# First projection from the normed input from page six on, nineteen pages in high and low halves, shift shared with ScalarE

**Profile.** How to read it: one execution, slowest core, us unless ns; L and a number is a source line. 1 busy time by engine, 2 the same in 40 slices (tenths; PEclk the granted TensorE clock), 3 DMA queues, 4 the chain that set the end, 5 groups by cost and what they waited for, 6 DMA issues and landing times.

```text
span 1410.2 us, 22241 instructions
## 1 busy us (share of the span) xinstructions
PE 1279.7 (91%) x8716; PEld 905.3 (64%) x8716; DVE 834.4 (59%) x1898; ACT 625.3 (44%) x1451; POOL 585.9 (42%) x390
## 2 busy tenths in 40 slices
PE   7999999999999999999999999999777878777786
PEld 6888897989999999997897544444222323222222
DVE  3865201455557873477446866667776666677754
ACT  4210232556566665553454444444443444444433
POOL 1100022514878888740044454444434443343341
PEclk9999999999999999999999999999999999999999
DMA  6332322334545555542369999999999999999995
GB/s 241 120 109 90 107 91 72 108 105 136 194 163 187 181 187 195 165 135 91 136 231 400 393 414 420 422 420 422 421 422 420 423 421 422 422 421 422 421 423 234
DMA packets 67652, 381.06 MB, mean 270 GB/s; under 512 B 7520, under 2 KB 7648, under 8 KB 34528
## 3 DMA queue, kind: packets, MB, share of 16 engines
q0 software_dynamic: 36864, 268.45, 45.9%
q1 hardware_dynamic: 29808, 107.49, 22.8%
q10 hardware_dynamic: 880, 3.76, 0.7%
HBM read 378.63 MB, written 1.05 MB: 269 GB/s over the span
## 4 chain that ended last, share of the span: by engine, by line
PE 61%; DMA 26%; DVE 5%; ACT 5%; issue 2%; POOL 1%; DVEq 0%; POOLq 0%; ACTq 0%
DMA arena_block<-in_experts,arena_block 25%; PE bank L429 25%; PE bank L1039 11%; PE bank L465 4%; PE bank L981 3%; PE bank L483 3%; DVE arena_block L2262 2%; PE bank L427 2%; PE bank L447 2%; PE bank L853 1%; PE bank L516 1%; ACT arena_block L1541 1%; PE bank L542 1%; ACT arena_block L1539 1%; POOL w_lo L2320 1%
## 5 line engine op out<-in xcount | busy, mean ns | idle before, releaser
L1039 PE MATMUL bank<-arena_block 128*128 128x512 f32 x1024 | 494.1, 618 | 102.3 <-ACT arena_block L1541 102.1
L1039 PEld LDWEIGHTS bank<-arena_block 128*128 128x128 f32 x1024 | 183.2, 192 | 399.8 <-ACT arena_block L1541 244.6
L2262 DVE SCALAR_TENSOR_TENSOR arena_block<-arena_block 128x1024 f32<-128x1024 f32 x256 | 313.4, 1225 | 198.9 <-DMA arena_block<-in_experts,arena_block 198.2
L2338 POOL DMA_INDIRECT arena_block<-in_experts,arena_block x256 | 273.6, 1069 | 376.4 <-PE bank L1039 347.4
L2320 POOL TENSOR_TENSOR w_lo<-ring,w_hi 128x1024 fp32r<-128x1024 f32 x108 | 262.3, 2449 | 184.3 <-ACT w_hi L1107 183.9
L1535 ACT ACTIVATE arena_block<-arena_block 128x1 f32<-128x1 f32 x256 | 51.6, 202 | 304.7 <-DVE arena_block L2262 304.4
L1107 ACT ACTIVATE w_hi<-ring 128x1024 fp32r<-128x1024 f32 x116 | 122.0, 1053 | 60.6 <-PE bank L465 28.8
L429 PE MATMUL bank<-arena_mix,ring 128*128 128x256 f32 x480 | 110.9, 388 | 0.0
L429 PE MATMUL bank<-x_hi,w_hi 128*128 128x256 f32 x384 | 109.2, 285 | 1.6 <-POOL w_lo L2320 1.5
L429 PE MATMUL bank<-x_lo,w_hi 128*128 128x256 f32 x384 | 108.7, 283 | 0.0
L429 PE MATMUL bank<-x_hi,w_lo 128*128 128x256 f32 x384 | 108.7, 283 | 0.0
(11 more groups left out here) (512 smaller groups left out, 2246.1 us busy)
## 6 DMA issues: line engine op xcount, KB each, us to landing
ring<-in_pages SPq DMA_DIRECT2D x189, 512.0 KB, 3.8
late<-in_pages SPq DMA_DIRECT2D x11, 512.0 KB, 6.1
arena_block<-in_experts,arena_block POOLq DMA_INDIRECT x256, 15.3
x_res<-in_xT SPq DMA_DIRECT2D x2, 512.0 KB, 6.0
arena_mix<-in_memT ACTq DMA_DIRECT2D x1, 1024.0 KB, 10.0
arena_block<-in_subkT ACTq DMA_DIRECT2D x1, 1024.0 KB, 4.8
out_tok<-arena_block SPq DMA_DIRECT2D x4, 256.0 KB, 4.7
const<-in_const ACTq DMA_DIRECT2D x1, 974.5 KB, 6.6
```

Of the source, the lines that this page charges most:

```text
L1039: last = mm(bank[2 * tt + j][:, :], diag[:, slot, :], uv[slot][:, D + j * 512:D + (j + 1) * 512], start=False, stop=stop)
L2262: stt(uv[s][:, 0:D], uv[s][:, 0:D], 1.0, htok[:, tt, :], ALU.mult, ALU.mult, accum_out=e_act[:, s:s + 1])\
L2338: nc.gpsimd.indirect_dma_start(out=uv[slot], out_offset=None, in_=A["experts"], in_offset=bass.IndirectOffsetOnAxis(ap=eidx[:, tt, m:m + 1 ...
```

**Starting point.**

| what | value |
|---|---|
| time, median of 3 (lowest to highest) | 1409.09 us (1407.11 to 1410.02) |
| the profiled execution: its time, its span | 1412.02 us, 1410.2 us |
| busy over the span: TensorE, VectorE, ScalarE, GpSimd | 91%, 59%, 44%, 42% |
| busy 40 to 80 us (of 40): TensorE, VectorE, ScalarE, GpSimd | 40.00, 36.02, 8.81, 6.30 us |
| busy 80 to 140 us (of 60): TensorE, VectorE, ScalarE, GpSimd | 59.74, 33.39, 4.62, 0.00 us |
| busy 140 to 200 us (of 60): TensorE, VectorE, ScalarE, GpSimd | 59.02, 10.55, 17.40, 4.71 us |
| granted TensorE clock, 20 to 40, then 40 to 200 us | 0.91, 1.00 |
| VectorE's memset of `DT` | 1.76 us at 41.53 us |
| TensorE's first page, sixth page, eighth page | begin at 8.64, 32.29, 42.23 us |
| TensorE's last page of `in_a` | begins at 130.57 us |

**Computes.**

```python
def rms_norm(x, g):
    return x * rsqrt(mean(x * x, -1) + 1e-6) * g
def token_shift(p, mu):                       # only the first 14 column tiles
    prev = pad(p, one token)[:, :-1]
    return p + (prev - p) * mu
h = rms_norm(x, norm1_g)
proj = h @ w_in                               # r, k, v, decay/iclr/gate inputs, sb q/k, memory q, ...
p = token_shift(proj[:, :1792], mu)
a = sigmoid(a0 + al @ a2)
w = -softplus(-(w0 + tanh(wl) @ w2)) - 0.5;  decay = exp(-exp(w))
kk = k * k_k;  kk = kk / max(sqrt(sum(kk * kk)), 1e-12)
k = k * (1 + (a - 1) * k_a)
```

**Modification.**

`in_a` is now read in three ways: pages 0 to 4 as before from `xg`; pages 5 and 6 whole, from the normed `hn`; pages 7 to 25 in halves, from `hn_hi_first` (made by ScalarE) and `hn_lo_early` (made by VectorE), with the low half in the ring slot. `norm_apply(0)` moves from behind tile 19 to behind tile 1. Tiles 5 to 25 need no norm factor any more: for 5 to 13 ScalarE writes (1 - mu) times the tile and VectorE adds mu times the tile one token earlier, straight from PSUM; for 14 to 25 ScalarE alone copies. ScalarE also makes `kk`, its square and the factor 1 + (a - 1) k_a; the decay scale moves into its exponentials. On GpSimd the tree sum of the memory's squares comes behind the second low half. `DT`'s memset and the memory's norm move behind tile 25, since `DT`'s room now holds high halves.

```diff
+SHIFTED, ROWED, FIRST_SPLIT = 14, 5, 7
+FIRSTS = list(range(PAGE0["in_a"] + FIRST_SPLIT, PAGE0["in_a"] + N_IN_A))
+IN_PLACE = FIRSTS + EARLY
+SPLIT = IN_PLACE + [p for p in range(SPLIT0, N_PAGES) if p not in WHOLE]
...
         def a_page(first, n=1):
-            linear("in_a", xg, part=(first, n))
+            for b in range(first, first + n):
+                if b < ROWED:
+                    linear("in_a", xg, part=(b, 1))
+                    continue
+                if b == ROWED:
+                    pe.wait_ge(S("norm_out"), 1)
+                if b == FIRST_SPLIT:
+                    pe.wait_ge(S("hn_low_early"), 1)
+                if b < FIRST_SPLIT:
+                    linear("in_a", hn, part=(b, 1))
+                else:
+                    linear("in_a", hn_hi_first, hn_lo_early, part=(b, 1))
...
+        def a_part(b):
+            act.wait_ge(S("page_done"), PAGE0["in_a"] + b + 1)
+            i = A_ORDER[b]
+            A_(proj[:, i, :], bank_of("in_a", b)[:, 0:T], ACT.Identity, scale=mu_rest[:, i:i + 1]).then_inc(S("in_a_part"), 1)
+        def a_copy(b):
+            act.wait_ge(S("page_done"), PAGE0["in_a"] + b + 1)
+            A_(proj[:, A_ORDER[b], :], bank_of("in_a", b)[:, 0:T], ACT.Copy).then_inc(S("in_a_copy"), 1)
+        def a_high(b):
+            high(PAGE0["in_a"] + b)
...
+        act.wait_ge(S("norm_out"), 1)
+        A_(hn_hi_first, hn, ACT.Copy).then_inc(S("hn_first"), 1)
+        a_high(7)
         act.wait_ge(S("b_pe"), B_PE["lora_up"])
...
+        a_high(8)
+        a_part(5)
+        act.wait_ge(S("in_a_out"), 6)
+        for ft in range(4):
+            A_(kk[:, ft, :], raw_k[:, ft, :], ACT.Identity, scale=V("k_k", ft))
+        for ft in range(4):
+            last = A_(tmp2[:, ft, :], raw_k[:, ft, :], ACT.Square, scale=V("k_k", ft))
+        last.then_inc(S("b_act"), 1)
+        a_high(9)
+        for ft in range(4):
+            last = A_(tmp1[:, ft, :], iclr[:, ft, :], ACT.Identity, scale=V("k_a", ft), bias=ka_rest[:, ft:ft + 1])
+        last.then_inc(S("b_act"), 1)
+        a_part(6)
...
         act.wait_ge(S("b_dve"), B_DVE["cum_ready"])
-        A_(tmp1, cc, ACT.Exp).then_inc(S("b_act"), 1)
-        A_(tmp2, cc, ACT.Exp, scale=-1.0).then_inc(S("b_act"), 1)
-        A_(tmp3, logw, ACT.Exp).then_inc(S("b_act"), 1)
+        A_(tmp1, cc, ACT.Exp, scale=DECAY_SCALE).then_inc(S("b_act"), 1)
+        a_part(11)
+        A_(tmp2, cc, ACT.Exp, scale=-DECAY_SCALE).then_inc(S("b_act"), 1)
+        a_high(14)
+        A_(tmp3, logw, ACT.Exp, scale=DECAY_SCALE).then_inc(S("b_act"), 1)
+        a_part(12)
...
+        def shift(b):
+            i = A_ORDER[b]
+            dve.wait_ge(S("in_a_part"), b - ROWED + 1)
+            stt(proj[:, i, 1:T], bank_of("in_a", b)[:, 0:T - 1], V("mu", i), proj[:, i, 1:T], ALU.mult, ALU.add).then_inc(S("in_a_out"), 1)
...
-        evict(1, True).then_inc(S("b_dve"), 1)
-        for b in range(2, 6):
-            last = evict(b, True)
+        evict(1).then_inc(S("b_dve"), 1)
+        norm_apply(0, x, "norm1_g", hn)
+        for b in range(2, ROWED):
+            last = evict(b)
...
+        dve.wait_ge(S("hn_first"), 1)
+        tt_(hn_lo_early, hn, hn_hi_first.bitcast(F32), ALU.subtract).then_inc(S("hn_low_early"), 1)
+        shift(5)
...
         near_cross(3)
+        dve.wait_ge(S("in_a_copy"), N_IN_A - SHIFTED)
+        v.memset(DT, 0.0)
+        norm_apply(1, mem_raw, "mem_g", memn)
         pairs_read(6)
...
+        square_tree(0)
         for n in range(len(SPLIT)):
             low(n)
+            if n == 1:
+                square_tree(1)
```

More of the change, by code:

```diff
@@ L44 @@
 EARLY = list(range(PAGE0["gate0"], PAGE0["gate0"] + 16))
-SPLIT = EARLY + [p for p in range(SPLIT0, N_PAGES) if p not in WHOLE]
+SHIFTED, ROWED, FIRST_SPLIT = 14, 5, 7
+FIRSTS = list(range(PAGE0["in_a"] + FIRST_SPLIT, PAGE0["in_a"] + N_IN_A))
+IN_PLACE = FIRSTS + EARLY
+SPLIT = IN_PLACE + [p for p in range(SPLIT0, N_PAGES) if p not in WHOLE]
 NTH = {p: i + 1 for i, p in enumerate(SPLIT)}
@@ L56 @@
 OWNER = [(OUT_SEM[s][0], OUT_SEM[s][1] + i) for s in TILED for i in range(TILES[s])]
+OWNER[SHIFTED:N_IN_A] = [("in_a_copy", i) for i in range(N_IN_A - SHIFTED)]
 DOWN_END = [PAGE0["down"] + (FT * (j + 1) - 1) // 8 + 1 for j in range(KT)]
@@ L90 @@
                 "gn_var sbq_spread gn_spread mk_spread z0 z1 cum0 cum1 sbo score mem_flip mem_out")
-B_ACT = numbered("lora_act lora_taken gate_taken kk_root exp_to exp_from exp_before fac_exp vtok_taken bktok_taken near_copied "
+B_ACT = numbered("lora_act lora_taken kk_sq ka_up gate_taken kk_root exp_to exp_from exp_before fac_exp vtok_taken bktok_taken near_copied "
                  "pp0 pp1 pp2 pp3 placed pp32 dd32 pp64 dd64 g0 u0 y0 g1 u1 y1 qk_root gn_root z0 z1 log0 log1 exp0 exp1 sbo "
                  "mexp0 mexp1 mexp2 mexp3 mem_flip mem_out")
-B_DVE = numbered("lora_in kk_sq kk_mean bonus_in kk_inv cum_ready fac v_ready bonus_done scaled near_read near_ready "
+B_DVE = numbered("lora_in kk_mean bonus_in kk_inv cum_ready fac bonus_done scaled near_read near_ready "
                  "pairs0 pairs1 inv0 pairs2 pairs3 pairs4 inv1 pairs5 pairs6 pairs7 inv2 inv3 dd32 state "
@@ L220, in build @@
     row, row2, col = at(W0 + 19736, T), at(W0 + 18200, T), at(W0 + 19992, 32)
+    mu_rest, ka_rest = at(W0 + 20024, SHIFTED), at(W0 + 20040, 4)
     ITEMS = 16
@@ L254, in build @@
     early_hi = [typed(start, f"early_hi{i}", 4).rearrange("p a b -> p (a b)") for i, start in enumerate((19968, W0 + 8192))]
+    first_hi = [typed(start, f"first_hi{i}", 4).rearrange("p a b -> p (a b)") for i, start in enumerate((13824, 14848))]
+    hn_hi_first = typed(9728, "hn_hi_first", KT)
     y_hi, y_lo = typed(18944, "y_hi", 8), typed(11776, "y_lo", 8)
@@ L267, in build, with high_room @@
     x_hi, x_lo = (sb(n, [P, KT, T], F32R) for n in ("x_hi", "x_lo"))
+    first_hi = [w_hi[:, 0, :], w_hi[:, 1, :]] + first_hi
+    def high_room(page):
+        if page in FIRSTS:
+            return first_hi[page % SLOTS]
+        if page in EARLY:
+            return early_hi[(page - EARLY[0]) % SLOTS]
+        return w_hi[:, page % SLOTS, :]
     ff_space = [nc.sbuf_tensor(n, [P, FT, T], F32R) for n in ("ff_hi", "ff_lo")]
@@ L363, in _ @@
         for page in range(SLOTS, LATE0 - 1):
-            if page - SLOTS in NTH and page - SLOTS not in EARLY:
+            if page - SLOTS in NTH and page - SLOTS not in IN_PLACE:
                 sp.wait_ge(S("lo_ready"), NTH[page - SLOTS])
@@ L405, in products @@
                 return [(ring[:, slot, :], hn if page in WHOLE else hi)]
-            if page in EARLY:
-                high, low = early_hi[(page - EARLY[0]) % SLOTS], ring_lo[:, slot, :]
+            if page in IN_PLACE:
+                high, low = high_room(page), ring_lo[:, slot, :]
                 return [(high, hi), (high, lo), (low, hi)]
@@ L600, in _ @@
         a_page(7, 2)
-        pe.wait_ge(S("b_dve"), B_DVE["kk_sq"])
+        pe.wait_ge(S("b_act"), B_ACT["kk_sq"])
         for ft in range(4):
@@ L619, in _ @@
         a_page(16)
-        pe.wait_ge(S("b_dve"), B_DVE["v_ready"])
+        pe.wait_ge(S("in_a_out"), SHIFTED)
         for tt in range(2):
@@ L709, in _ @@
         last.then_inc(S("b_pe"), 1)
-        pe.wait_ge(S("hn_low_early"), 1)
+        pe.wait_ge(S("hn_high"), 1)
         linear("gate0", hn_hi, hn_lo_early, part=(0, 1))
@@ L1105, in high @@
             act.wait_ge(S("page_done"), page - 3)
-            w = early_hi[(page - EARLY[0]) % SLOTS] if page in EARLY else w_hi[:, page % SLOTS, :]
-            A_(w, ring[:, page % SLOTS, :], ACT.Copy).then_inc(S("hi_ready"), 1)
+            A_(high_room(page), ring[:, page % SLOTS, :], ACT.Copy).then_inc(S("hi_ready"), 1)
         def high_ahead(page):
@@ L1150, in _ @@
         A_(gT[:, 2:4, :], two(bank[5][:, :], T), ACT.Copy).then_inc(S("b_act"), 1)
+        a_part(7)
+        a_high(10)
+        a_part(8)
+        a_high(11)
         act.wait_ge(S("b_dve"), B_DVE["kk_mean"])
         A_(row[0:8, :], row[0:8, :], ACT.Sqrt).then_inc(S("b_act"), 1)
+        a_part(9)
+        a_high(12)
+        a_part(10)
+        a_high(13)
         act.wait_ge(S("b_dve"), B_DVE["cum_ready"])
-        A_(tmp1, cc, ACT.Exp).then_inc(S("b_act"), 1)
-        A_(tmp2, cc, ACT.Exp, scale=-1.0).then_inc(S("b_act"), 1)
-        A_(tmp3, logw, ACT.Exp).then_inc(S("b_act"), 1)
+        A_(tmp1, cc, ACT.Exp, scale=DECAY_SCALE).then_inc(S("b_act"), 1)
[4 more added lines that the diff above has]
+        a_part(12)
         act.wait_ge(S("b_dve"), B_DVE["fac"])
-        A_(fac, fac, ACT.Exp).then_inc(S("b_act"), 1)
+        A_(fac, fac, ACT.Exp, scale=DECAY_SCALE).then_inc(S("b_act"), 1)
+        a_high(15)
+        a_part(13)
         norm_root(1)
+        a_high(16)
+        a_high(17)
+        a_copy(14)
+        a_high(18)
+        a_copy(15)
         act.wait_ge(S("b_pe"), B_PE["vtok"])
@@ L1163, in _ @@
         last.then_inc(S("b_act"), 1)
+        a_copy(16)
+        a_high(19)
+        a_copy(17)
+        a_high(20)
```

(93 more changed lines are left out.)

**Effect.** New time over old: 1.0082, so slower.

| | before | after |
|---|---|---|
| time, median | 1408.83 us | 1420.12 us |
| lowest to highest | 1407.11 to 1410.02 us | 1418.82 to 1423.31 us |
| span of the profiled execution | 1410.2 us | 1417.0 us |

The ratio is 1.0082, with a 95% interval of 1.0070 to 1.0094: the change makes the kernel slower by 11 us. The profiled execution before took 1412.02 us, more than its median, and the one after is the quickest of its four, so the two traces differ by 6.8 us only.

What follows compares the result with a forecast made beforehand. The prediction took TensorE to bound the stage, if the other engines feed it. Gain 15.0 - 1.4 (pairs wait) - 1 (small waits) = 12.6, about 13 us less: 1396 us, range 1393.5 to 1402 us.

Steps and rivals of the forecast that it cites:

- the step that failed: VectorE, busy 36.02 of 40 us from 40 to 80 us, loses shift operations and evictions, so little waiting is expected there.
- a page in halves costs 2.86 us and a whole one 3.65: TensorE's first projection: nineteen pages in halves gain 0.79 us each, 15.0 us in all.
- landing, high half and low half fit into three pages of the ring: Feeding the halves takes 7.3 us per page; three pages ahead in the ring give 8.6 us plus small products.
- the moved norm is done near 30 us: The norm moved behind the second eviction ends near 30 us, before page five needs it at 32.29 us.
- the eighth product of the pairs waits 1.4 us for VectorE: Behind page 25, VectorE's about 7.4 us of work stands against about 6 us of TensorE's, giving back about 1.4 us.
- 1 us goes to small waits: ScalarE, in program order, sits at a VectorE result before it can round a page; another 1 us may be lost.
- The strongest way to the other side: ScalarE's order makes high halves late: 4.5 us a page, 19 pages add 16 us, 1425 us; slower had chance 0.04.

**Why the prediction was wrong.**

The forecast was 1396 us, 13 us faster; measured were 1420.1 us against 1408.8, 11 us slower.

**The main cause of the outcome is that GpSimd's new subtractions hold up VectorE on the path to the inverse of the key norm.** Four scans went from 1.4 to 7.5 us and four products from 1.7 to 5.7 us; TensorE waited 6.5 us for the inverse and then ran at the lower clock for another 3.9 us. With five of the subtractions cut to 32 columns, TensorE's work unchanged, the wait was gone and the kernel took 1412.7 us: 7.5 of the 11.3 us came back. Six such subtractions alone, added to the kernel before at about the same place, stretched the same scans to 5.5 us and made it 16 us slower (1425.5 us); there TensorE waited 6.8 us for VectorE to empty a PSUM bank and 2.0 us for the inverse. So the collision is shown by taking it away and by adding it alone, and that it costs this kernel its wait for the inverse is shown by taking it away.

This is the step that failed: "VectorE was nearly full from 40 to 80 us (36.02 of 40), but it loses three of four shift operations on nine tiles and all of twelve evictions. ... I expect little waiting here." The load did fall, to 27.5 of 40 us, and the wait came all the same. The step counted VectorE's operations and priced them at their durations beside an idle GpSimd. Those durations do not hold beside a busy one. The trace before already had the sign: the four products of 128x256 at 43.21 us took 4.72 us beside GpSimd's tree sum (41.33 to 47.79 us), and the four of the same form at 38.75 us, ahead of it, took 1.14 us.

```profile
41.33 6.46 POOL L2349 TENSOR_TENSOR arena_mix<-arena_mix 128x1024 f32<-128x1024 f32 x3 [24.24 <-DVE arena_mix L1699]
```

```profile
38.75 1.14 DVE L1697 TENSOR_SCALAR arena_mix<-arena_mix,vec 128x256 f32<-128x256 f32 x4
...
43.21 4.72 DVE L1703 TENSOR_SCALAR arena_mix<-arena_mix,vec 128x256 f32<-128x256 f32 x4
```

The inverse also had no slack: it ended at 61.6 us and TensorE used it at 61.68 us. After the change TensorE's quicker work brought it there at 57.2 us, and the inverse ended at 63.7 us: 4.5 of the 6.5 us of waiting are time that TensorE had gained, and 2.1 us are lateness against the kernel before. With the five short subtractions the inverse ended at 57.4 us, and nothing waited.

The Trainium skill, "SBUF — State Buffer", section "SBUF: two separate sides", has the mechanism: VectorE and GpSimd share a port pair that is locked exclusively for a whole instruction. By the same section a VectorE operation in a two-port mode contends for it with GpSimd, and one with two SBUF inputs does where the GpSimd operation reads SBUF. This case's runs agree: beside GpSimd an operation with two SBUF inputs took 2.13 us in place of 0.42 and one with a single SBUF input (1024 columns, tensor with scalar) 2.83 in place of 0.69, while a neighbour with one PSUM input stayed at 0.41 us.

**A second cause was not in the prediction at all.** TensorE stands still on issue, with no semaphore that the profile shows to wait for, when it is given more instructions in this stretch. A page in halves shows in the trace as 24 pairs of a weight load and a product, in 3.06 us, where a whole one shows as 16 in 3.65 us. In the trace after, 6.1 us are on issue between 90 and 170 us against 0.3 before, and 1.5 us more go to the low clock behind the longest gap. In the kernel before, with nothing added but 16 more of the quickest products in each of twelve places (3.2 us of work), 8.7 us of such gaps appeared and it took 1423.6 us. With the last seven pages put back whole, the gaps behind them vanished and the time was 1419.1 us, not longer, though by the price of a page they cost 4 us more. With five short subtractions and the last twelve pages whole it took 1410.7 us, not longer than with the short subtractions alone (1.0008 of the kernel before, against 1.0024; the intervals just touch), though those pages cost 7 us more. Shown is that more TensorE instructions make these gaps, and that they can open later, in code that is the same. That they are late loads of the instruction queue is argued. The 192 added products show as 768 more instructions (23009 in place of 22241) and as three more packets of instructions (68 in place of 65). The gap of 2.1 us opens between 97.13 and 99.55 us, and the only instruction packet from 93.25 to 102.00 us is this one, in the DMA queues of the trace after from 97.00 to 97.25 us (packets, MB, share of 16 engines):

```profile
q8 instruction: 1, 0.02, 27.8%
```

The Trainium skill, "Runtime: NRT & Kernel Launch", section "Instruction fetch mechanics", says that instructions are refilled in 16 KiB blocks, a block fetched while the one before is executed, and mostly hidden. The pages of the profile agree with the blocks (66 packets in this queue after, 1.08 MB in all, and 256 added instructions for each added packet in the kernel with more products). If the gaps are such loads, that they are mostly hidden does not hold in this stretch, where 6.1 us were measured; no run here settles it.

Point by point for the rest:

- That a page in halves costs 2.86 us and a whole one 3.65, 15.0 us less in all: too much. From start to the start of the next work a page in halves takes 3.06 us, since the first and last product stand 0.1 us further from their neighbours. The term is 11.2 us by this price, and 10.1 us added up over the nineteen pages, since a whole page costs less than 3.65 us where another follows it (67.65 us for nineteen, 3.56 each). The 2.86 was read inside a run of products, the 3.65 at its borders.
- That landing, high half and low half fit into three pages of the ring, with GpSimd's 2.45 us under TensorE's 2.86: right. The trace after has no wait of TensorE for a half beyond a weight load of 0.4 us. What GpSimd's time costs is paid by VectorE.
- That the moved norm is done near 30 us, ahead of page five: right; it ended at 29.56 us and page five began at 31.98 us.
- That the eighth product of the pairs waits 1.4 us for VectorE: right in kind, 0.6 us plus up to 0.8 us on issue just ahead of it.
- That 1 us goes to small waits while ScalarE is held by its order: ScalarE held no page back that TensorE was waiting for. But VectorE stood idle for 6.3 us (38.3 to 44.6 us) until ScalarE had made the factor 1 + (a - 1) k_a, and the scans stand behind that wait in VectorE's order. The kernel with five short subtractions has the same idle time and no wait for the inverse, so it is not enough by itself; what another order would give back was not tested.
- The strongest way to the other side named there was ScalarE's fixed order making every page late, at 1425 us. The time came near it, but the mechanism did not occur.

Left open: up to 1.3 us of the 7.15 us that the two traces differ by at the first page of `gate0`; what the gaps on issue are; and why the time of the changed kernels spreads more (1409.6 to 1416.7 us with five short subtractions) than that of the kernel before. In the one trace of that kernel the lower clock was granted more often, but I did not test it.

**What to carry to other kernels.**

Before giving GpSimd steady work beside VectorE, list VectorE's operations on the critical path that read SBUF alone, and price each with one GpSimd operation added; those here that read a PSUM bank stayed free. Put the time at which the waiting engine will now arrive beside the time at which the result is ready: the quicker engine uses up the slack. Look in the trace before for one form with two durations: it shows the collision before it is built. Count instructions as well as time: where very small products already follow one another, splitting large ones into more instructions can cost more than it saves, and the loss can stand many microseconds behind the edit. Price a new form from the start of a group to the start of the next group, as the old one.

**What the runs showed of the hardware.**

- A scan of 128x128 with both inputs in SBUF took 1.35 us for four alone and 7.47 us for four beside GpSimd's subtractions, which themselves took 3.31 us in place of 2.45 where they met. A VectorE operation of 0.42 us took 2.13 us there, nearly as long as one subtraction of GpSimd (2.45 us).
- A wait of 6.5 us was followed by a spread of key norms of 3.78 us in place of 1.99, and a gap of 2.1 us on issue was followed by the lower clock too (products 0.22 us apart in place of 0.12), while one of 2.4 us in the kernel with the last seven pages whole was not (granted clock 1.00). A wait can cost more than its own length.
- TensorE stood still for 0.3 to 3.2 us at a time with no semaphore to wait for, in stretches where 32x32 products (1.22 us for 64) alternate with pages; 8.4 us more than before came with 192 added products that cost 3.2 us.
